# Second attention: the score products of a unit in the order 128, 128, 64, 64 rows

## The edit

The loop over the two key heads becomes two loops: first both products with q's large part (128 rows), then both products with q's small part (64 rows). Operands, banks, waits and the final signal are the same.

```diff
         for g in range(NKV):
-            own, out = slice(g * HD, (g + 1) * HD), self.s_banks[u % 2][g][:, lo:hi]
-            w.e.matmul(out, q_hi[g][:, c, :], self.kz[g][:, k0 + lo:k0 + hi], start=True, stop=False)
-            end = w.e.matmul(out, q_lo[own, c, :], self.kz[g][own, k0 + lo:k0 + hi], start=False, stop=True)
+            w.e.matmul(self.s_banks[u % 2][g][:, lo:hi], q_hi[g][:, c, :], self.kz[g][:, k0 + lo:k0 + hi], start=True, stop=False)
+
+        for g in range(NKV):
+            own = slice(g * HD, (g + 1) * HD)
+            end = w.e.matmul(self.s_banks[u % 2][g][:, lo:hi], q_lo[own, c, :], self.kz[g][own, k0 + lo:k0 + hi],
+                             start=False, stop=True)
         end.then_inc(self.scored.h, 1)
```

## The program it belongs to

```python
    def one_block(i):
        start = i * BLOCK
        qb = lax.dynamic_slice_in_dim(q, start, BLOCK, axis=1)
        kb = lax.dynamic_slice_in_dim(kp, start, span, axis=1)
        vb = lax.dynamic_slice_in_dim(vp, start, span, axis=1)
        ...
        logits = jnp.einsum('bqkrd,bjkd->bkrqj', qb, kb).astype(jnp.float32) * scale + bias
        logits = jnp.where(valid, logits, -jnp.inf)
        m = jnp.maximum(jnp.max(logits, axis=-1, keepdims=True), sink_l)
        p = jnp.exp(logits - m)
        denom = jnp.sum(p, axis=-1, keepdims=True) + jnp.exp(sink_l - m)
        return jnp.einsum('bkrqj,bjkd->bqkrd', (p / denom).astype(vb.dtype), vb)
```

## Where the time went without the edit

| what | measured |
|---|---|
| median of three runs | 4069.35 us |
| the profiled execution | 4069.9 us, its span 4068.0 us |
| TensorE matmul busy, VectorE busy over the span | 88%, 46% |
| first and last start of the small-part products (L2061) | 2284.3 us, 2544.4 us |
| TensorE busy from 2330 to 2530 us | 194.36 of 200 us |
| VectorE busy from 2330 to 2530 us | 145.72 of 200 us |
| granted clock 2284-2304, 2304-2324, 2324-2330 us | 0.50, 0.53, 1.00 |
| granted clock, ten stretches of 20 us from 2330 us on | 0.66, 0.84, 0.93, 0.72, 0.66, 0.83, 0.90, 0.76, 0.66, 1.00 |
| granted clock 2530-2550 us | 1.00 |

### Its profile

One profiled execution on the slowest core, in us unless ns is written; L12 is line 12 of the kernel. 1 busy time (PEld: TensorE's weight loads), 2 busy tenths in 40 slices (PEclk: granted clock), 3 DMA queues, 4 the chain that ended last, 5 costly groups with the idle time before them and its releaser, 6 DMA issues. The chain is left out here.

```text
span 4068.0 us, 56439 instructions
## 1 busy us (share of the span) xinstructions
PE 3590.0 (88%) x21710; PEld 2994.9 (74%) x21711; DVE 1863.6 (46%) x4393; ACT 1358.0 (33%) x2957; POOL 1006.6 (25%) x1112
## 2 busy tenths in 40 slices
PE   6999999948899977879969599896399999999998
PEld 5788778846777766759934366675399999999997
DVE  3421342035555558832211377323755565565553
ACT  4112311135566551134310244222143333334342
POOL 3200210023433333334400232244112112121221
PEclk9999999978999999989979578897699999999999
DMA  5423342186566636523250532223266666666664
GB/s 161 122 65 97 113 125 73 57 158 176 139 152 156 153 107 236 191 72 101 74 163 0 101 63 50 99 104 120 72 203 208 217 203 211 207 213 209 206 208 118
DMA packets 514530, 559.78 MB, mean 138 GB/s; under 512 B 55252, under 2 KB 437044, under 8 KB 510294
## 3 DMA queue, kind: packets, MB, share of 16 engines
q1 hardware_dynamic: 447782, 475.07, 37.3%
q0 software_dynamic: 60352, 79.78, 9.5%
q10 hardware_dynamic: 6128, 1.32, 0.2%
HBM read 436.90 MB, written 119.10 MB: 137 GB/s over the span
## 5 line engine op out<-in xcount | busy, mean ns | idle before, releaser
L994 ACT ACTIVATE probs<-scores,rows 128x256 f32<-128x256 f32 (+1 forms) x576 | 261.2, 454 | 246.1 <-DVE rows L1037 245.2
L1037 DVE CUSTOM_DVE_ANT_0 scores<-bank,band 128x256 f32<-128x256 f32 (+1 forms) x576 | 187.6, 363 | 296.9 <-PE bank L944 213.8
L172 PE MATMUL bank<-w_hi,hT_hi 128*128 128x512 f32 x768 | 310.4, 404 | 0.8 <-POOL hT_lo L631 0.8
L943 PE MATMUL bank<-at_k,at_qhi 128*128 128x256 f32 (+1 forms) x576 | 233.4, 412 | 82.3 <-DVE rows L1037 48.1
L173 PE MATMUL bank<-w_lo,hT_hi 128*128 128x512 f32 x768 | 305.7, 398 | 0.0
L174 PE MATMUL bank<-w_hi,hT_lo 128*128 128x512 f32 x768 | 305.5, 398 | 0.0
L943 PEld LDWEIGHTS bank<-at_k,at_qhi 128*128 128x128 f32 x576 | 158.3, 275 | 84.5 <-DVE rows L1037 49.7
L2625 ACT ACTIVATE e_sil<-bank 128x256 f32<-128x256 f32 x128 | 49.0, 383 | 490.1 <-PE bank L174 490.1
L944 PE MATMUL bank<-at_k,at_qlo 128*128 128x256 f32 (+1 forms) x576 | 208.0, 368 | 0.0
L760 POOL TENSOR_TENSOR w_ada<-w_ada,c_act 128x1024 f32<-128x1024 f32 x48 | 91.0, 1895 | 417.5 <-DMA b_ada<-in_b_ada 235.4
L2667 DVE TENSOR_TENSOR e_hid<-e_sil,bank 128x256 f32<-128x256 f32 x128 | 53.3, 416 | 270.8 <-ACT e_sil L2625 270.8
(11 more groups left out here) (355 smaller groups left out, 10949.9 us busy)
## 6 DMA issues: line engine op xcount, KB each, us to landing
e_raw<-in_w_gate SPq DMA_DIRECT2D x64, 1024.0 KB, 5.2
e_raw<-in_w_up SPq DMA_DIRECT2D x64, 1024.0 KB, 5.6
e_raw<-in_w_down SPq DMA_DIRECT2D x64, 1024.0 KB, 5.3
w_raw<-in_w_in SPq DMA_DIRECT2D x48, 512.0 KB, 3.7
w_ada<-in_w_ada SPq DMA_DIRECT2D x48, 512.0 KB
s_o<-rows SPq DMA_DIRECT2D x288, 66.0 KB, 3.7
o_in<-s_o SPq DMA_DIRECT2D x48, 396.0 KB, 4.3
s_qkT<-qkT_hi SPq DMA_DIRECT2D x48, 256.0 KB, 2.3
```

Of the source, the lines that this page charges most:

```text
L172: pe.matmul(out, left.hi, right.hi, start=start, stop=False)
L943: w.e.matmul(out, s["q_hi"][h][:, qs], s["k"][h][:, ks], start=True, stop=False)
L994: end = w.e.activation(pr[:, h, lo:], sc[:, h, lo:], ACT.Exp, bias=row[:, P + h:P + h + 1], scale=-1.0, accum_out=row[:, P + 2 + h:P + 3 + h])
L1037: end = w.e.tensor_tensor_reduce(sc[:, h, lo:], bank[:, h * 2 * P + lo:(h + 1) * 2 * P], self.band[:, lo:], 1.0, 3e38, ALU.add, ALU.min, r ...
```

## Expected

TensorE was taken to bound the second attention; removing two exposed weight loads per unit would gain 27 us without overlap of the 64-row products, 39 us with it. Taking 34 us gave 4035 us, 8 times in 10 between 4003 and 4050 us.

## Timing with the edit

Faster: a run takes 1.5% less time than it did.

The kernel became faster: 4008.93 us (4005.56 to 4014.92) against 4072.11 us, the median of four runs of the kernel before (4069.35 us was that of the first three), a ratio of 0.985 with a 95% interval of 0.9831 to 0.9868. That is 63 us, inside the predicted range, but nearly twice the 34 us forecast.

A forecast was written before the change was run, and what follows sets the result against it.

The forecast's parts named there:

- 43 units at the full and 21 at the lower clock: Second attention, from mean clock 0.77: without overlap 43 x 0.38 + 21 x 0.50 = 27 us, with it 39 us.
- that allowance: Second attention: a denser stream that keeps the full clock longer would add to the gain; allowed for in the range's low end.
- The other side: Second attention: new TensorE waits for VectorE hold the lower clock in the 43 units too, 2.6 us more each, kernel 4170 us; slower 0.04.

## Afterwards

### Why the prediction was right about the way and half right about the size

**What bounded the stage.** The prediction took TensorE as the limit of the second attention, with VectorE 0.48 us of waiting behind it in a unit of 3.36 us. That was right: at full clock a unit became 2.86 us, and VectorE's wait vanished.

**What the change removes.** The prediction held that a weight load is not pulled ahead when the number of rows changes, at about 0.19 us for each change, and that two of four changes go. That was right, but for where the four stand: the first of the four score products follows value products on 128 rows, so that the fourth change lies before the transposes; the idle load before the first product (0.17 us) stayed. The four products took 1.48 us before and 0.91 us after. With all products on 128 rows and the order left as it was, so that no change of rows was left among them, products behind the first started 0.17 to 0.18 us apart, each load running under the product before it, and the kernel took 4012.94 us, as fast as the reordered one (4008.93 us). So the cause is the change of rows, not where the small products stand. The Trainium skill, "TensorEngine Tiling (Array Packing)", section "Key Properties", says that changing the tiling mode drains the engine; this trace fits that, with 0.37 us from start to start across a change of rows and 0.17 us without one.

**Whether the 64-row products overlap.** The prediction left this open: a unit would gain 0.38 us without an overlap and, capped by VectorE, 0.48 us with one. They do overlap: two products took 0.37 us, and the unit gained 0.50 us. Put on the same 64 rows they took 0.55 us, a unit 2.98 us (0.38 us gained), and the kernel 4019.71 us. So the overlap is worth some 8 us by the length of the units (11 us by the medians, whose intervals overlap).

**Which term was mis-sized.** The gain was worked out at the clock of before: 43 units at the full and 21 at the lower clock, 27 to 39 us. The shorter unit, counted at full clock, gave 64 x 0.50 = 32 us, close to what was forecast. But the split between the clocks did not stay: the mean granted clock of the stage rose from 0.77 to 0.91, so that by an estimate from these means the lower level held for about 120 us of the stage before and 36 us after. Had all 64 units of before run at 3.36 us, they would have taken about 215 us of the 260 measured, so 45 us went to the lower clock and the stalls around it; after, 64 x 2.86 = 183 of 196 us, so 13 us. The 32 us between them are the half of the 63 us that the forecast left out of its sum and only allowed for in its low end. That 4008.93 us lies in the range of 4003 to 4050 us is owed to that allowance, which had no sum behind it; it was in part luck.

**Why the clock rose.** The stage begins at the lower level, 1.2 GHz. The kernel before left it about 39 us after its first product, the changed one after about 18 us. Later falls follow stalls: GpSimd subtracts eight parts of a later weight, `w_out`, among the units, 2.35 us each; a VectorE operation caught by one takes about 2 us more, and TensorE runs dry for 0.8 us before, and for 1.6 to 1.7 us at seven of the eight with the changed order. Before, the clock fell behind all seven stalls that came at full clock, for about 7 or 14 us each; with the changed order it fell behind five of eight, for about 3 us each. Two results show that the stalls start these falls, and that the density of the stream decides whether and for how long. With the eight subtractions and the copies before them moved ahead of the units the order of before, too, held a clock of 1.00 for 180 us on end, and the two orders differed by 38 us (4071.52 and 4033.86 us) instead of 63. And with three products done again in each unit of the changed order, so that a unit was 3.33 us long as before but full of products, TensorE had seven stalls of 0.9 us and the clock fell behind none of them; its mean was 0.97 and the kernel took 4026.9 us, 50 us less than before. The Trainium skill, "TensorE: Matmul & The Clock Gate", section "What's actually happening", says that the clock is set by how busy the engine has been recently; the two kernels with units of the same length fit that, 0.77 with the idle loads and 0.97 with products in their place. The profile's busy share of matmul does not show this density: it was 98% of the stage before, 96% with the products added and 93% with the changed order alone.

**The other side.** The prediction feared that waits for VectorE would hold the lower clock in all units, 4170 us. Waits for VectorE did appear (0.19 us before a unit's transposes), and the clock rose all the same.

The main cause, in short: two exposed weight loads per unit went (32 us), and the denser stream they left behind reached the full clock sooner, at the start of the stage and after stalls that were there before and after (about 31 us). With the stalls taken out of both orders the change was worth 38 us, so that about 25 of the 63 us hang on the stalls. How the 63 us divide depends on the order in which the two are counted, since a unit at the lower clock also gains more from a load removed.

### What to carry to other kernels

Put products of the same number of rows next to each other: each change cost 0.2 us at full clock here, in the middle of a stream that looked fully busy. When the granted clock of a stage is a mean of the two levels, look at short windows for what starts each fall, and ask what a change does to the time until the clock is back; a sum made at the old clock can miss half of the gain. Long GpSimd operations among short VectorE ones start the falls; moving them ahead of the units did not pay here, since TensorE stood still for 30 us meanwhile (4071.52 us in the order of before, and 4033.86 us in the changed order, 25 us more than with the operations left in place).

### What the runs showed of the hardware that was not expected

- A unit of the same length (3.33 us against 3.36) with three products more and two idle loads less had a mean clock of 0.97 against 0.77, and the kernel took 50 us less. Against the changed order alone the three products cost about 13 us (a gain of 50 us instead of 63), although 64 units longer by 0.47 us make 30 us; the higher clock (0.97 against 0.91) fits the rest.
- A GpSimd subtraction of 2.35 us held up a VectorE operation on 2 elements of each row, which took 2.00 us instead of 0.16 us. The Trainium skill, "GPSIMD Engine Reference", in the table that opens section 1, lists SBUF interfaces shared with VectorE; the rows fit that, but no run here tells which of the two engines' accesses collide.
- A longer gap of TensorE (1.74 us in the changed kernel, 0.79 us before) did not mean a longer time at the lower clock (about 3 us or none against 7 to 14 us).
